# A decoder step on one core: the front in three spans instead of two

## The chip, the cores and the metric

The kernel runs on one core of a Trainium2 chip. The metric is the device time of one execution in microseconds; lower is better. An execution is one inference step of a one-layer decoder over 1024 prompt tokens and 32 sample tokens (8 sequences of 4).

## What is computed

For every token, with a shift, a scale and a gate made from the conditioning `c` (the modulation):

```python
mod = silu(c) @ w_ada + b_ada                 # six parts: sh1, sc1, g1, sh2, sc2, g2
n1 = rms_norm(x, norm1_w) * (1 + sc1) + sh1
h = n1 @ w_in                                 # 1024 x 8704
oa = hgrn(...)                                # gated linear recurrence, 4 heads, state 128 x 128
ob = merge(attention g for g in 3 groups)     # (window, dilation) = (128,1), (512,4), (2048,16), 4 heads each
x = x + g1 * ((sigmoid(ga) * (oa @ w_branch_a) + sigmoid(gb) * (ob @ w_branch_b)) @ w_out)
n2 = rms_norm(x, norm2_w) * (1 + sc2) + sh2
x = x + g2 * peer(n2)
# peer: q = n2 @ peer_wq, 8 heads; two rows of 128 key scores a head; the best 16 of the pairs;
#       sum over 8 x 16 picks of softmax * gelu(n2 . u[pick]) * v[pick], u and v of 16384 x 1024
```

A query of attention sees its own residue modulo the dilation, itself and the 128 before it. The recurrence and attention carry state from earlier tokens to later ones; everything else is per token. Everything is float32. The keys and values, the recurrent states and both `x` are outputs.

## The kernel before, in words

**The front and the experts.** All that comes before the picked experts is "the front". It is a sequence of phases, each a block of all engines with a barrier behind it: `norm_phase`, `project_phase` (h), `hgrn_phase`, `attention_phase`, `merge_phase`, `branch_phase`, `out_phase`, `norm_phase`, `query_phase` (scores). `front` in `build` (L2333) runs this sequence once for a span of tokens. There are two spans (L2262): `_p`, tokens 0 to 511, alone; and `_q`, tokens 512 to 1023 and the 32 samples, beside the experts. Ahead of both, `mod_phase` computes the modulation: 12 blocks of 512 columns of `w_ada`, 2 MB each, two slots.

**The parts.** The experts' work is cut into 528 parts (`Experts`, L1866). A part takes one pick of 256 (token, head) pairs: POOL gathers two tiles of 128 rows of 8 KB (u and v together, L2014), DVE takes the dot products (L2120), ACT the gelu and two diagonal matrices (L2146 to L2158), and PE adds the weighted v rows with four matmuls of 512 columns (L2201). A tile of 128 tokens has 64 parts; the samples have 16. Five parts have room in the ring. DVE also makes the picks of the next 16 parts from the stored scores (`pick`), so the parts of a tile can't start before that tile's `query_phase` has stored them.

**How they share the engines.** `Beside` (L1822) hands out parts by cost: each phase calls `beside.pe(us)`, `beside.dve(us)` and so on after a unit of its own work, and whenever `us * pace * rate` has added up to a whole part, that engine's share of the part is put there, in program order. The rate is 234 parts over 2011 units of cost (`FRONT_PARTS`, `FRONT_US`); the paces stand in `PACE`. `_p` has `Alone`, which hands out nothing. Between the spans stands `experts_start` (the first picks and the first gather), and behind `_q` `experts_rest` does parts 234 to 527.

**Projection.** `project_phase` goes through `w_in` in 17 blocks of 512 columns. 7 blocks give transposed columns (4 units of 128 columns, tokens streaming), 10 give rows (one unit a tile of 128 tokens, 512 columns streaming); 6 of these are q and k, where DVE applies norm and rotation before the store. In `_p` the weights are split by POOL into a high and a low part (L414, L415), and a product is three fp32r matmuls; a half block is 1 MB and there are two of them in flight. `_q` does plain float32 matmuls, each in two records of the trace, and needs no split. SP's order in both is: load of block n+1, then the stores of the units of block n.

**Attention.** `attention_tiles` lists 12 jobs of 128 queries a span: 4 of group 0, 4 of group 1 (one residue), 4 of group 2 (4 residues of 32 rows). A job has one or two tiles of 128 keys: 15 tiles in `_p`, 24 in `_q`. In `_q` two of the 24 (group, sequence) pairs of the samples' caches go with each job: SP loads 1 MB of keys and a broadcast of the queries, POOL multiplies (L1004), DVE reduces.

The lines the prediction speaks of: `mod_phase` L115; `project_phase` L331, its matmuls L489 and L492; L723 the end of a tile of the recurrence; L1004; L1091 the end of an attention job; `Beside`; `Experts`; L2262 to L2268.

Of the kernel before, what the change touches and what calls it, by code (L numbers as in the profile page):

```python
# [45 lines left out]
class Span:  # L46
# [9 lines left out]
    @property  # L56
    def tiles(self):
        out = [(k, P, self.first + k * P) for k in range(min(self.count, BLOCK) // P)]
        if self.samples:
            out.append((len(out), S_TOK, SEQ))  # L60
        return out
# [45 lines left out]
def wait_apart(eng, sem, value, done_sem, done_value):  # L107

    if not isinstance(value, int):
        value = eng.to_reg(value)  # L110
    eng.wait_ge(done_sem, done_value)
    eng.wait_ge(sem, value)

def mod_phase(nc, ph, const, x, dram):  # L115

    sb, psum, sem = ph.sb, ph.psum, ph.sem
    R = 1 + DEC_B
    N_BLOCKS = 6 * D // BLOCK
    c_rows = sb("c_rows", [R, D])  # L120
    silu_c = sb("silu_c", [R, D])
    c_t = sb("c_t", [P, DC, R])
    bias = sb("ada_bias", [R, 6 * D])
    w = sb("ada_w", [P, 2, DC, BLOCK])
    out = sb("mod_rows", [R, 2, BLOCK])
    c_psum = psum("c_psum", [P, DC, R])
    acc = psum("mod_acc", [R, 2, BLOCK])
    c_loaded, silu_done, c_turned, c_copied = sem("c_loaded"), sem("silu_done"), sem("c_turned"), sem("c_copied")
    w_loaded = [sem("ada_w0_loaded"), sem("ada_w1_loaded")]
    product_done, row_ready = sem("mod_product_done"), sem("mod_row_ready", START)  # L130
    stored = [sem("mod0_stored", START), sem("mod1_stored", START)]
    w_dram = x["w_ada"][0].rearrange("(c p) n -> p c n", p=P)
    block = ph.block()

    @block.sync
    def _(sp):
        sp.dma_start(c_rows[0:1, :], x["c_prompt"]).then_inc(c_loaded, 16)
        sp.dma_start(c_rows[1:R, :], x["c_sample"]).then_inc(c_loaded, 16)
        sp.dma_start(bias[:], x["b_ada"][0:1, :].broadcast_to([R, 6 * D])).then_inc(c_loaded, 16)
        for s in range(2):  # L140
            sp.dma_start(w[:, s], w_dram[:, :, s * BLOCK:(s + 1) * BLOCK]).then_inc(w_loaded[s], 16)
        with sp.Fori(1, N_BLOCKS // 2) as i:
            for s in range(2):
                sp.wait_ge(product_done, 2 * i + s - 1)
                sp.dma_start(w[:, s], w_dram[:, :, bass.ds((2 * i + s) * BLOCK, BLOCK)]).then_inc(w_loaded[s], 16)

    @block.scalar
    def _(act):
        act.wait_ge(c_loaded, 48)
        nc.scalar.activation(silu_c[:], c_rows[:], ACT.Silu).then_inc(silu_done, 1)  # L150
        with act.Fori(0, N_BLOCKS // 2) as i:
            for s in range(2):
                act.wait_ge(row_ready, 2 * i + s + 1 + START)
                act.dma_start(dram["mod"][:, bass.ds((2 * i + s) * BLOCK, BLOCK)], out[:, s, :]).then_inc(stored[s], 16)
        for s in range(2):
            act.wait_ge(stored[s], 16 * (N_BLOCKS // 2) + START)

    @block.tensor
    def _(pe):
        pe.wait_ge(silu_done, 1)  # L160
        for c in range(DC):
            ins = nc.tensor.transpose(c_psum[:, c, :], silu_c[:, c * P:(c + 1) * P], const["ident"][0:R, 0:R])
        ins.then_inc(c_turned, 1)
        pe.wait_ge(c_copied, 1)
        with pe.Fori(0, N_BLOCKS // 2) as i:
            for s in range(2):
                pe.wait_ge(w_loaded[s], 16 * i + 16)

                wait_apart(pe, row_ready, ((2 * i + s) - 1 if s else 2 * i) + START, c_copied, 1)
                for c in range(DC):  # L170
                    ins = nc.tensor.matmul(acc[:, s, :], c_t[:, c, :], w[:, s, c, :], start=(c == 0), stop=(c == DC - 1))
                ins.then_inc(product_done, 1)

    @block.vector
    def _(dve):
        dve.wait_ge(c_turned, 1)
        nc.vector.tensor_copy(c_t[:], c_psum[:]).then_inc(c_copied, 1)
        with dve.Fori(0, N_BLOCKS // 2) as i:
            for s in range(2):
                dve.wait_ge(product_done, 2 * i + s + 1)  # L180
                dve.wait_ge(stored[s], 16 * i + START)
                nc.vector.tensor_tensor(out[:, s, :], acc[:, s, :], bias[:, bass.ds((2 * i + s) * BLOCK, BLOCK)],
                                        ALU.add).then_inc(row_ready, 1)
# [687 lines left out]
M_OWN, M_BEFORE, M_FOUR, M_FOUR_BEFORE = range(4)  # L871
RES = 4

def attention_tiles(span):

    def window(n):
        return lambda t: [(slice(0, P), t[n * P:(n + 1) * P, :])]

    def stream(r, n):
        return lambda t: [(slice(0, P), t[0:SEQ, :].rearrange("(i r) c -> r i c", r=GROUPS[1][1])[r][n * P:(n + 1) * P])]

    def four(m, n):
        return lambda t: [(slice(e * S_TOK, (e + 1) * S_TOK),
                           t[0:SEQ, :].rearrange("(i r) c -> r i c", r=GROUPS[2][1])[m * RES + e][n * S_TOK:(n + 1) * S_TOK])
                          for e in range(RES)]

    b = span.first // BLOCK
    out = []  # L890
    for n, _, at in span.full:
        m = at // P
        out.append((0, window(m), [(window(m), M_OWN)] + ([(window(m - 1), M_BEFORE)] if m else [])))
    for r in range(GROUPS[1][1]):
        out.append((1, stream(r, b), [(stream(r, b), M_OWN)] + ([(stream(r, b - 1), M_BEFORE)] if b else [])))
    for m in range(GROUPS[2][1] // RES):
        out.append((2, four(m, b), [(four(m, b), M_FOUR)] + ([(four(m, b - 1), M_FOUR_BEFORE)] if b else [])))
    return out

def attention_phase(nc, ph, span, beside, const, consts, dram, caches, s_t):

    sb, psum, sem = ph.sb, ph.psum, ph.sem
    jobs = attention_tiles(span)
    N = len(jobs)
    E = max(len(keys) for _, _, keys in jobs)
# [3 lines left out]
    q_t, k_t = sb("q_t", [P, HEADS, P]), sb("k_t", [P, HEADS, E, P])  # L910
    masked = sb("masked", [P, 2, HEADS, E, P])
# [3 lines left out]
    masks = sb("att_masks", [P, 4, P])  # L915
    turned = psum("att_turned", [P, RING_T, HEADS, P])
    scores = psum("att_scores", [P, HEADS, E, P])
# [16 lines left out]
    parts_of = lambda j: 4 if jobs[j][0] == 2 else 1  # L934
    qk_landed = lambda j: 16 * sum(parts_of(i) * (1 + len(jobs[i][2])) for i in range(j % 2, j + 1, 2))
    v_landed = lambda j: 16 * sum(parts_of(i) * len(jobs[i][2]) for i in range(j % 2, j + 1, 2))
    result_landed = lambda j: 16 * sum(parts_of(i) for i in range(j % 2, j + 1, 2))

    @block.sync
    def _(sp):  # L940
        qk, rows = dram["qk"], dram["h_r"]

        def load_keys(j):
            if j >= N:
                return
            g, queries, keys = jobs[j]
            s = j % 2
            at_least(sp, scores_done, j - 1)
            for at, src in queries(qk[:, g * WIDTH:(g + 1) * WIDTH]):
                sp.dma_start(q_raw[at, s, :], src).then_inc(qk_in[s], 16)  # L950
            for e, (of_key, _) in enumerate(keys):
                for at, src in of_key(qk[:, NQ + g * WIDTH:NQ + (g + 1) * WIDTH]):
                    sp.dma_start(k_raw[at, s, e, :], src).then_inc(qk_in[s], 16)

        def load_values(j):
            if j >= N:
                return
            g, _, keys = jobs[j]
            s = j % 2
            at_least(sp, summed_done, j - 1)  # L960
            for e, (of_key, _) in enumerate(keys):
                for at, src in of_key(rows[:, R_V + g * WIDTH:R_V + (g + 1) * WIDTH]):
# [13 lines left out]
        sp.dma_start(masks[:].rearrange("p a b -> p (a b)"), consts["att_masks"]).then_inc(masks_in, 16)  # L976
# [5 lines left out]
        for j in range(N):  # L982
            g, queries, _ = jobs[j]
# [4 lines left out]
            for at, dst in queries(dram["att"][g]):  # L988
# [3 lines left out]
        for s in range(2):  # L992
            sp.wait_ge(stored[s], result_landed(N - 2 + s))
# [14 lines left out]
    def _(pe):  # L1008
# [3 lines left out]
        def turn(srcs):  # L1012
            at_least(pe, turned_copied, turns[0] - RING_T + 1)
            for h in range(HEADS):
                ins = nc.tensor.transpose(turned[:, turns[0] % RING_T, h, :], srcs(h), ident[:])
# [3 lines left out]
        def score(j):  # L1019
            if j >= N:  # L1020
                return
            _, _, keys = jobs[j]
            s, k = j % 2, len(keys)
            pe.wait_ge(qk_in[s], qk_landed(j))
            turn(lambda h: q_raw[:, s, h * DH:(h + 1) * DH])
            for e in range(k):
                turn(lambda h: k_raw[:, s, e, h * DH:(h + 1) * DH])
            pe.wait_ge(turned_copied, turns[0])
            at_least(pe, masked_done, j)
            for h in range(HEADS):  # L1030
                ins = nc.tensor.matmul(scores[:, h, 0:k, :], q_t[:, h, :], k_t[:, h, 0:k, :], start=True, stop=True)
            ins.then_inc(scores_done, 1)

        def sum_values(j):
            _, _, keys = jobs[j]
            s, k = j % 2, len(keys)
            pe.wait_ge(probs_ready, j + 1)
            for e in range(k):
                turn(lambda h: masked[:, s, h, e, :])
# [3 lines left out]
            for h in range(HEADS):  # L1043
                for e in range(k):
                    ins = nc.tensor.matmul(summed[:, h, :], probs_t[:, h, e, :], v_raw[:, s, e, h * DH:(h + 1) * DH],
# [10 lines left out]
    def _(dve):  # L1056
# [4 lines left out]
        def mask(j):  # L1061
            if j >= N:
                return
            _, _, keys = jobs[j]
            s, k = j % 2, len(keys)
            dve.wait_ge(scores_done, j + 1)
            at_least(dve, summed_done, j - 1)
            for e, (_, which) in enumerate(keys):
                ins = nc.vector.tensor_tensor(masked[:, s, :, e, :], scores[:, :, e, :],
                                              masks[:, which:which + 1, :].broadcast_to([P, HEADS, P]), ALU.add)  # L1070
            ins.then_inc(masked_done, 1)
# [1336 lines left out]
```

## Time and profile before

| | |
|---|---|
| median of 3 runs | 5217.21 us (5217.03 to 5220.5) |
| the profiled execution | 5212.88 us |
| its span, first to last instruction | 5211.1 us |
| PE / DVE / POOL / ACT busy | 68% / 53% / 30% / 26% |
| mean granted TensorE clock | 0.787 |
| moved by DMA | 1473.84 MB, mean 283 GB/s |

The rows come from the profiled execution, whose own time is 1.8 us over its span and 4.3 us under the median.
### The profile page before, as it was taken

How to read it: one execution, taken by the hardware profiler on the slowest of the kernel's cores; microseconds unless marked ns; L12 is line 12 of the kernel's file. 1: busy time of each engine (PE TensorE's matmuls, PEld its weight loads, DVE VectorE, ACT ScalarE, POOL GpSimd, SP SyncE). 2: the span in 40 equal slices, each digit the busy share in tenths (PEclk: the TensorE clock that was granted, in tenths of full speed). 3: DMA queues.
4: the chain of work that ended last, by engine and by line, in shares of the span. 5: the costliest groups of instructions: out<-in, count | busy, mean ns of one | idle time of the engine just before them, and what ended most of it. 6: DMA issues, size and time to landing. Idle time of an engine off the chain costs nothing. (4 is left out here: it accounts for less than half of the span.)

```text
span 5211.1 us, 43611 instructions
## 1 busy us (share of the span) xinstructions
PE 3568.9 (68%) x13193; PEld 1872.3 (36%) x13193; DVE 2775.7 (53%) x7540; ACT 1363.1 (26%) x4585; POOL 1559.3 (30%) x1191
## 2 busy tenths in 40 slices
PE   6799776682899996764435677869655555555556
PEld 1678553561543364442212344546211111111111
DVE  1171333314355434657556665354677777777775
ACT  0121232002145323323222222032233332333332
POOL 0455000031211221115343332021344444444443
PEclk9899667885999997567766767879777777777778
DMA  6334124324777785568988999576899999999998
GB/s 220 132 126 142 44 79 130 115 74 162 271 271 282 282 301 202 214 230 324 346 314 332 421 392 356 196 253 228 338 427 413 418 426 413 413 413 410 426 420 356
DMA packets 428310, 1473.84 MB, mean 283 GB/s; under 512 B 40686, under 2 KB 166542, under 8 KB 292867
## 3 DMA queue, kind: packets, MB, share of 16 engines
q0 software_dynamic: 152064, 1107.36, 52.8%
q1 hardware_dynamic: 261428, 356.29, 20.4%
q10 hardware_dynamic: 14584, 7.43, 0.5%
q8 instruction: 103, 1.69, 0.1%
q14 instruction: 131, 1.07, 0.1%
HBM read 1403.58 MB, written 74.57 MB: 284 GB/s over the span
## 5 line engine op out<-in xcount | busy, mean ns | idle before, releaser
L2201 PE MATMUL expert_acc<-uv_ring,diag 128*64 128x512 f32 x4096 | 1390.0, 818 | 966.8 <-ACT diag L2146 915.5
L2014 POOL DMA_INDIRECT uv_ring<-in_peer_uv,pick_idx x1056 | 1176.7, 1114 | 2538.5 <-PE expert_acc L2201 2159.3
L2120 DVE SCALAR_TENSOR_TENSOR uv_ring<-uv_ring,n_pairs 128x1024 f32<-128x1024 f32 x1056 | 1279.1, 1226 | 411.4 <-DMA uv_ring<-in_peer_uv,pick_idx 410.7
L2201 PEld LDWEIGHTS expert_acc<-uv_ring,diag 128*64 128x64 f32 x4096 | 318.5, 172 | 1927.4 <-ACT diag L2146 1351.6
L2146 ACT ACTIVATE diag<-half_pattern,pick_weight 128x64 f32<-128x64 f32 x1024 | 298.7, 338 | 617.2 <-DVE pick_weight L2089 616.6
L2155 ACT ACTIVATE gelu_cube<-dots_now 128x2 f32<-128x2 f32 x528 | 106.1, 201 | 1084.2 <-DVE uv_ring L2120 1054.7
L492 PE MATMUL h_acc_q<-in_w_all_q,n_all_q 128*128 128x512 f32 (+1 forms) x800 | 354.4, 597 | 0.0
L2087 DVE SCALAR_TENSOR_TENSOR gelu_now<-gelu_tanh,dots_now 128x2 f32<-128x2 f32 x528 | 84.8, 161 | 386.1 <-ACT gelu_tanh L2158 316.8
L2158 ACT ACTIVATE gelu_tanh<-gelu_cube,dots_now 128x1 f32<-128x1 f32 x1056 | 253.1, 286 | 16.3
L489 PE MATMUL h_acc_q<-n_all_q,in_w_all_q 128*128 128x272 f32 x896 | 214.0, 398 | 16.4 <-DMA in_w_all_q<-in_w_in 16.4
L492 PEld LDWEIGHTS h_acc_q<-in_w_all_q,n_all_q 128*128 128x128 f32 (+1 forms) x800 | 135.5, 174 | 217.1 <-issue 217.0
L489 PEld LDWEIGHTS h_acc_q<-n_all_q,in_w_all_q 128*128 128x128 f32 x896 | 169.5, 191 | 71.3 <-issue 19.5
L1683 POOL CAST wq_hi_p<-wq_raw_p 128x1024 fp32r<-128x1024 f32 x16 | 16.6, 1037 | 592.5 <-DMA wq_raw_p<-in_peer_wq 584.1
L1004 POOL TENSOR_TENSOR q_broadcast_q<-past_keys_q,q_broadcast_q 128x2048 f32<-128x2048 f32 x24 | 107.9, 4500 | 180.1 <-DMA q_broadcast_q<-qk_rows_dram 180.0
L2156 ACT ACTIVATE gelu_cube<-gelu_cube,gelu_a 128x2 f32<-128x2 f32 x528 | 156.0, 296 | 17.2
L415 POOL TENSOR_TENSOR in_w_lo_p<-in_w_p,in_w_hi_p 128x2048 fp32r<-128x2048 f32 x34 | 156.1, 4592 | 2.7
L414 POOL CAST in_w_hi_p<-in_w_p 128x2048 fp32r<-128x2048 f32 x34 | 64.5, 1896 | 308.8 <-DMA in_w_p<-in_w_in 308.8
L492 PE MATMUL h_acc_p<-in_w_lo_p,n_hi_p 128*128 128x512 f32 x320 | 126.4, 395 | 15.7 <-DVE h_stage_p L472 15.2
L1716 PE MATMUL peer_q_acc_q<-n_all_q,wq_raw_q 128*128 128x272 f32 x512 | 127.0, 408 | 0.9 <-DMA wq_raw_q<-in_peer_wq 0.9
L492 PE MATMUL h_acc_p<-in_w_hi_p,n_hi_p 128*128 128x512 f32 x320 | 125.9, 393 | 0.0
L492 PE MATMUL h_acc_p<-in_w_hi_p,n_lo_p 128*128 128x512 f32 x320 | 125.8, 393 | 0.0
L442 ACT COPY h_stage_q<-h_acc_q 128x272 f32<-128x272 f32 (+2 forms) x76 | 33.3, 438 | 348.6 <-PE h_acc_q L489 212.6
(410 smaller groups left out, 5080.4 us busy)
## 6 DMA issues: line engine op xcount, KB each, us to landing
in_w_p<-in_w_in SPq DMA_DIRECT2D x34, 1024.0 KB, 7.7
in_w_all_q<-in_w_in SPq DMA_DIRECT2D x17, 2048.0 KB, 12.9
ada_w<-in_w_ada SPq DMA_DIRECT2D x12, 2048.0 KB, 8.0
q_broadcast_q<-qk_rows_dram SPq DMA_DIRECT2D x24, 1024.0 KB, 20.7
uv_ring<-in_peer_uv,pick_idx POOLq DMA_INDIRECT x1056, 14.7
past_keys_q<-in_cache_kv_g SPq DMA_DIRECT2D x16, 1024.0 KB, 17.7
past_rows_q<-in_cache_kv_g SPq DMA_DIRECT2D x16, 1024.0 KB, 19.4
score_pair<-scores SPq DMA_DIRECT2D x66, 128.0 KB, 6.9
```

Source lines behind the costliest of these rows:

```text
L415: nc.gpsimd.tensor_tensor(w_lo[:, n % 2, c], raw[:, half], w_hi[:, n % 2, c].bitcast(F32), ALU.subtract).then_inc(split_done, 1)
L489: ins = nc.tensor.matmul(acc[:, s, 0:k], w_part[:, b, c, at * P:(at + 1) * P], n_part[:, c, t0:t0 + k], start=start, stop=stop)
L492: ins = nc.tensor.matmul(acc[0:k, s, 0:WB], n_part[:, c, at * P:at * P + k], w_part[:, b, c, :], start=start, stop=stop)
L1004: nc.gpsimd.tensor_tensor(q_heads, keys, q_heads, ALU.mult).then_inc(prods_done, 1)
L1716: ins = nc.tensor.matmul(acc[:, v % SLOTS, 0:n], w_part[:, u % 2, c, :], n_part[:, c, t0:t0 + n], start=(c == 0 and e == 0), stop=(c == DC ...
L2014: pool.indirect_dma_start(self.ring[:, 2 * slot + s, :], None, self.x["peer_uv"][0], bass.IndirectOffsetOnAxis(ap=self.idx[:, q % 2, s, k: ...
L2120: ins = dve.scalar_tensor_tensor(out=row, in0=row, scalar=1.0, in1=self.n2[:, tile % 2, s if tile < LAST_TILE else 0, :], op0=ALU.mult, op ...
L2146: ins = act.activation(self.diag[:, part % DIAGS, s, 0:pattern.shape[1]], pattern[:], ACT.Copy, scale=self.weight[:, part % DIAGS, s:s + 1])
L2155: link(act.activation(cube, dots, ACT.Square))
L2156: link(act.activation(cube, cube, ACT.Identity, bias=self.const["gelu_a"][:], scale=GELU_B))
L2158: ins = act.activation(tanh[:, s:s + 1], cube[:, s:s + 1], ACT.Tanh, scale=self.dots[:, k, s:s + 1])
L2201: ins = pe.matmul(self.acc[s * 64:(s + 1) * 64, c, :], self.diag[:, part % DIAGS, s, :], rows, start=first, stop=last)
```

## The change

The front has three spans: `_p` of tokens 0 to 255, `_q` of 256 to 639, `_r` of 640 to 1023 with the samples. Only `_p` splits its weights.

- `mod_phase` becomes a class `Modulation` with 14 turns. Six turns (the products of blocks 0 to 5, the rows of 0 to 3 stored) run ahead of `_p`; the rest runs beside `project_phase` of `_p`, handed out by a `Beside` over 150 units of cost. The 8 products of a block go to four row groups of the accumulator; ACT copies them out, one matmul adds the four, DVE adds the bias. There are three slots for weights.
- `attention_jobs` makes jobs from pieces of rows of any residues: 6 jobs with 7 key tiles in `_p`, 11 with 22 in `_q`, 11 with 22 in `_r`. In group 1 of `_q` and `_r` a job has 96 queries, in group 2 four residues of 24 rows; in group 2 of `_p` eight of 16. Each piece is a transfer of its own. Masks are held by job, and one instruction masks all keys. The 24 cache pairs go three to a job.
- `experts_start` is gone. `Opening` runs inside `query_phase` of `_p`: behind head 2 the first picks and gather, behind heads 3 to 7 the parts 0-1, 2-6, 7-11, 12-17, 18-23. Ahead of these SP waits, after heads 2, 4 and 6, for the stored scores.
- `_q` hands out parts 24 to 113, `_r` 114 to 305; `experts_rest` does 306 to 527. Scores are loaded at part 2 of 16 for the next 16 (before: at 12 for the ones after), picks are made in parts 4 to 15 (before: 0 to 11).

```diff
-SPANS = (Span("_p", 0, 512, ((0, 512),), 512, False, True), Span("_q", 512, 544, ((0, 272), (272, 272)), 512, True, False))
+SPANS = (Span("_p", 0, 256, ((0, 256),), 512, False, True), Span("_q", 256, 384, ((0, 384),), 512, False, False),
+         Span("_r", 640, 416, ((0, 416),), 512, True, False))
-FRONT_PARTS = 234
-FRONT_US = 2011.0
+MOD_US = 150.0
+FRONT_PARTS = (114, 306)
+FRONT_US = (1035.7, 1623.1)
@@ Modulation
+    def pe(self, t):
...
+            for c in range(DC):
+                rows = slice(c % 4 * QUARTER, (c % 4 + 1) * QUARTER)
+                ins = pe.matmul(self.acc[rows, t % 2, :], self.c_t[:, c, :], self.w[:, t % MOD_SLOTS, c, :], start=(c < 4), stop=(c >= 4))
...
+            pe.matmul(self.sum[:, b % 2, :], self.fold[:, 0:MOD_ROWS], self.part[:, b % 2, :], start=True, stop=True).then_inc(self.sum_done, 1)
@@ attention_jobs
+            together = 1
+            while 2 * together <= r and 2 * together * (hi - lo) <= P and 2 * together * (hi - max(0, lo - N_BACK)) <= 2 * P:
+                together *= 2
+            sets = [(list(range(k, k + together)), lo, hi) for k in range(0, r, together)]
@@ query_phase
-    SLOTS = 2 if span.samples else 3
+    SLOTS = 2
...
+        def after(h):
+            if beside.reads_scores(h):
+                sp.wait_ge(stored[0], 16 * stores[0] * h)
+            beside.after_head("sp", h)
@@
+class Opening(Alone):
+    FROM = {3: 0, 4: 2, 5: 7, 6: 12, 7: 18, 8: 24}
...
+    def after_head(self, name, h):
+        if h == 2 and name in self.begin:
+            self.begin[name]()
+        if h in self.FROM:
+            for i in range(self.FROM[h], self.FROM[h + 1]):
+                self.turn[name](i)
@@ Experts
-        if i < N_PARTS and i % TOPK == 12:
+        if i < N_PARTS and i % TOPK == 2:
             for s in range(2):
-                self.load_scores(i // TOPK + 2, s)
+                self.load_scores(i // TOPK + 1, s)
...
-        if q + 1 < N_GROUPS and r < 12:
-            self.pick(q + 1, r // 6, r % 6)
+        if q + 1 < N_GROUPS and r >= 4:
+            self.pick(q + 1, (r - 4) // 6, (r - 4) % 6)
@@ build
-        front(SPANS[0], Alone(), False)
-        experts = Experts(nc, keep, bank, const, x, dram, y_p[0], y_s.rearrange("b t d -> (b t) d"))
-        phase(experts_start, "_start", True, experts)
-        beside = Beside(experts, FRONT_PARTS, FRONT_US)
-        front(SPANS[1], beside, True)
+        front(SPANS[0], Alone(), False, opening)
+        begun = Opening.FROM[PH]
+        for span, until, us in zip(SPANS[1:], FRONT_PARTS, FRONT_US):
+            beside = Beside(later[0], until, us, begun)
+            front(span, beside, True, None)
+            begun = until
```

## Rows read from the trace of the kernel before

**Rows 1.** Stretches, modulation and span _p, phase by phase; the last is `experts_start`.
```profile
2.00:109.00 107.00, 86.11 (x200) 18.19 (x200) 8.38 (x13) 2.34 (x2) 0.00 (x0) 1.00 0.71 240
109.00:146.00 37.00, 7.88 (x32) 6.28 (x32) 21.84 (x22) 6.95 (x13) 0.00 (x0) 0.51 0.30 99
146.00:558.00 412.00, 376.93 (x1632) 309.06 (x1632) 110.05 (x264) 60.51 (x260) 219.56 (x68) 0.97 0.37 130
560.00:723.00 163.00, 108.29 (x536) 90.71 (x536) 71.48 (x192) 47.31 (x57) 0.00 (x0) 0.51 0.10 27
723.00:828.00 105.00, 68.64 (x384) 58.87 (x384) 31.11 (x63) 44.88 (x139) 0.00 (x0) 0.74 0.45 138
829.00:858.00 29.00, 4.46 (x16) 2.86 (x16) 20.15 (x52) 0.85 (x4) 0.00 (x0) 0.50 0.33 110
858.00:1023.00 165.00, 123.40 (x416) 81.67 (x416) 51.85 (x78) 16.68 (x22) 0.00 (x0) 0.85 0.38 128
1023.00:1200.00 177.00, 135.92 (x656) 114.01 (x656) 29.07 (x64) 11.40 (x24) 53.99 (x32) 0.85 0.28 77
1200.00:1225.00 25.00, 0.00 (x0) 0.00 (x0) 19.00 (x82) 2.08 (x5) 0.81 (x1) 0.50 0.38 109
```
**Rows 2.** Stretches, span _q: norm, project, hgrn, attention, merge, branch to norm, query.
```profile
1225.00:1307.00 82.00, 18.95 (x64) 9.44 (x64) 40.66 (x91) 26.11 (x56) 13.98 (x14) 0.54 0.59 222
1307.00:2005.00 698.00, 683.27 (x2208) 336.06 (x2208) 309.60 (x1036) 232.37 (x796) 146.72 (x128) 0.99 0.76 277
2007.00:2326.00 319.00, 214.21 (x916) 133.35 (x916) 187.77 (x555) 104.49 (x250) 58.45 (x56) 0.60 0.59 210
2330.00:2714.00 384.00, 164.42 (x766) 91.17 (x768) 237.02 (x415) 100.83 (x339) 168.95 (x84) 0.72 0.88 325
2727.00:3195.00 468.00, 318.37 (x1253) 152.27 (x1253) 307.48 (x878) 113.01 (x456) 156.18 (x144) 0.68 0.95 381
3195.00:3440.00 245.00, 182.69 (x736) 124.52 (x736) 99.95 (x240) 55.83 (x130) 31.30 (x29) 0.84 0.69 240
3440.00:3679.00 239.00, 208.76 (x996) 151.19 (x992) 108.20 (x318) 63.63 (x182) 47.10 (x38) 0.91 0.67 227
```
**Rows 3.** Stretches, `experts_rest`: parts 234 on, and the last of them.
```profile
3679.00:5130.00 1451.00, 802.12 (x2248) 177.99 (x2248) 1070.25 (x3063) 449.90 (x1756) 634.85 (x564) 0.73 1.00 416
5130.00:5211.00 81.00, 60.04 (x128) 13.66 (x128) 41.72 (x87) 21.16 (x84) 24.41 (x22) 0.94 0.77 313
```
**Rows 4.** Waits between 3679 and 5130: total us, times, longest.
```profile
DVE uv_ring L2120 <- DMA uv_ring<-in_peer_uv,pick_idx: 230.4, 231, 6.7
```
**Rows 5.** Tile `in_w_p`: POOL's two instructions (ns), and its loads' time to landing.
```profile
L414 POOL CAST in_w_hi_p<-in_w_p x34: 1889/1896/1907, 151.5 to 526.5; 128x2048 fp32r<-128x2048 f32 x34
L415 POOL TENSOR_TENSOR in_w_lo_p<-in_w_p,in_w_hi_p x34: 4492/4601/4676, 153.5 to 528.4; 128x2048 fp32r<-128x2048 f32 x34
DMA to landing us min/median/max: 6.0/7.7/9.1
```
**Rows 6.** Timeline of SP's queue, loads of `in_w_p`: start us, us.
```profile
232.54 1.05 SPq L384 DMA_DIRECT2D in_w_p<-in_w_in  x2
254.30 1.24 SPq L384 DMA_DIRECT2D in_w_p<-in_w_in  x2
284.93 2.40 SPq L384 DMA_DIRECT2D in_w_p<-in_w_in  x2
```
**Rows 7.** Groups by line on PE, 1307 to 2005: count | busy us, mean ns | idle.
```profile
L492 PE MATMUL h_acc_q<-in_w_all_q,n_all_q 128*128 128x512 f32 (+1 forms) x800 | 354.4, 597 | 0.0
L489 PE MATMUL h_acc_q<-n_all_q,in_w_all_q 128*128 128x272 f32 x896 | 214.0, 398 | 16.4 <-DMA in_w_all_q<-in_w_in 16.4
L2201 PE MATMUL expert_acc<-uv_ring,diag 128*64 128x512 f32 x512 | 124.0, 605 | 0.0
```
**Rows 8.** Timeline of DVE, ends of two attention jobs with two key tiles.
```profile
754.86 0.69 DVE L1091 COPY att_result_p<-att_summed_p 128x512 f32<-128x512 f32 x1 [0.89 <-PE att_summed_p L1045]
763.31 0.69 DVE L1091 COPY att_result_p<-att_summed_p 128x512 f32<-128x512 f32 x1 [0.89 <-PE att_summed_p L1045]
```

More of the change, by code:

```diff
@@ L57, in tiles @@
     def tiles(self):
-        out = [(k, P, self.first + k * P) for k in range(min(self.count, BLOCK) // P)]
+        out = [(k, P, self.first + k * P) for k in range(self.count // P)]
         if self.samples:
@@ L868, in cached @@
     return rows.rearrange("h (j r) d -> j h r d", r=GROUPS[g][1])[:, :, 0:DEC_T, :]
[L871 to L897, printed above, removed]
-    return out
+N_BACK = P
@@ new lines, with count, widths, total @@
+@dataclass
+class Job:
+    group: int
+    queries: list
+    keys: list
+    mask: int = 0
+    @property
+    def count(self):
+        return sum(hi - lo for _, lo, hi in self.queries)
+    @property
+    def widths(self):
+        return [sum(hi - lo for _, lo, hi in tile) for tile in self.keys]
+    @property
+    def total(self):
+        return sum(self.widths)
+    @property
+    def starts(self):
+        return [sum(self.widths[:e]) for e in range(len(self.keys))]
+    def placed(self, pieces, table):
+        r = GROUPS[self.group][1]
+        streams = table[0:SEQ, :].rearrange("(i r) c -> r i c", r=r)
+        out, at = [], 0
+        for residue, lo, hi in pieces:
+            out.append((slice(at, at + hi - lo), streams[residue][lo:hi]))
+            at += hi - lo
+        return out
+    def open_to(self):
+        rows = lambda pieces: np.array([(residue, i) for residue, lo, hi in pieces for i in range(lo, hi)])
+        q, k = rows(self.queries), rows([piece for tile in self.keys for piece in tile])
+        back = q[:, None, 1] - k[None, :, 1]
+        return (q[:, None, 0] == k[None, :, 0]) & (back >= 0) & (back <= N_BACK)
@@ L1617, in query_phase, with heads @@
     block = ph.block()
-    def heads(query, norm, rest):
+    def heads(query, norm, rest, after):
         query(0, 0)
@@ L1694, in _ @@
         split(0)
-        heads(query, lambda h: None, rest)
+        heads(query, lambda h: None, rest, lambda h: beside.after_head("pool", h))
     @block.tensor
@@ L1739, in rest @@
                 beside.pe(C_S)
-        heads(query, norm, rest)
+        heads(query, norm, rest, lambda h: beside.after_head("pe", h))
     @block.vector
@@ L1775, in rest @@
                 beside.dve(C_S)
-        heads(query, norm, rest)
+        heads(query, norm, rest, lambda h: beside.after_head("dve", h))
     @block.scalar
@@ L1805, in rest @@
                 beside.act(C_S)
-        heads(query, norm, rest)
+        heads(query, norm, rest, lambda h: beside.after_head("act", h))
 class Alone:
@@ L2330, in build, with front @@
         consts_phase(nc, lambda name: nc.alloc_semaphore(name=name), const)
-        phase(mod_phase, "", False, const, x, dram)
-        def front(span, beside, busy):
+        def front(span, beside, busy, opening):
             T, N = span.count, len(span.tiles)
@@ L2372, in build @@
-        front(SPANS[0], Alone(), False)
-        experts = Experts(nc, keep, bank, const, x, dram, y_p[0], y_s.rearrange("b t d -> (b t) d"))
-        phase(experts_start, "_start", True, experts)
-        beside = Beside(experts, FRONT_PARTS, FRONT_US)
-        front(SPANS[1], beside, True)
-        assert all(n == FRONT_PARTS for n in beside.taken.values()), (beside.taken, beside.due)
-        phase(experts_rest, "_rest", True, experts, FRONT_PARTS)
+                with ExitStack() as last:
+                    if not busy:
+                        n_hi, n_lo = both(last, "n2", "right")
+                    with ExitStack() as rows:
+                        x1 = held(rows, "x1_held", [P, N, D], side="right")
+                        phase(out_phase, tag, busy, span, beside, const, x, dram, x_rows, mix, x1)
+                        late.close()
+                        if busy:
+                            n_hi, n_lo = both(last, "n2")
+                        phase(norm_phase, tag + "2", busy, span, beside, const, x["norm2_w"], dram["mod"], 3 * D, 4 * D, n_hi, n_lo, None, x1, n2_rows)
+                    phase(query_phase, tag, True, span, opening() if opening else beside, const, x, dram, n_hi, n_lo)
```

388 lines of the change are left out of this document (231 added, 157 removed).

## The prediction

> **What bounds the kernel now.** I read the stretches phase by phase first. `experts_rest` runs with the DMA engines 1.00 busy at 416 GB/s; its 564 gathers are 282 parts in 1451 us, **5.15 us a part** [rows 3], and DVE waits there 231 times for a gather to land [rows 4]. So a part left for the end costs 5.15 us, whatever the other engines do. The first span is the other extreme: 1223 us from the modulation to `experts_start`, the DMA engines 0.10 to 0.71 busy, and not one part summed [rows 1]. The second span, 2454 us, lies between, with 234 parts: its projection is PE's (683 of 698 us busy, DMA 0.76), its attention and merge are nearly DMA's (0.88 and 0.95) [rows 2]. The parts of a tile can't run before its scores are stored, and 234 is close to the 256 parts of the first span's 512 tokens. The change raises it: 24 parts beside the first span, 90 beside the second, 192 beside the third, 306 in all against 234.
>
> **What is won** is clear: 72 fewer parts at the end, 72 x 5.15 = 370 us. The end goes from 1532 us [rows 3] to 1162 us. The change is faster if the front, now 3679 us, stays under 4049 us. So the sum is of the front. Margin for a part beside front work: from below 1.94 us, what 64 parts cost PE in the projection (124.0 us [rows 7]); from above the 5.15 us of a busy DMA. Where a phase is a chain of short steps (recurrence, attention, branches) I take 4.0: four tiles of recurrence with the samples and 28 parts take 319 us against 163 for four tiles alone [rows 1, 2], which leaves 156 us; 28 parts at 4.0 leave 44 us for the samples' tile, about one tile alone (163/4).
>
> **Span _p, 256 tokens.**
> - Modulation: 12 blocks took 107 us with the DMA engines 0.71 busy, so 0.71 x 107 / 12 = 6.3 us of transfer a block [rows 1]. Six blocks are loaded ahead: 6 x 6.3 + some 7 us of start = 45 us; 54 (half of 107) is the upper end, 38 the lower. The other six hide in the projection.
> - Norm: DVE's 21.8 us halve: 37 - 11 = 26 us.
> - **Projection: the step that decides most.** PE's 376.9 us for 17 blocks [rows 1] are 22.2 us a block, the period of the loads (254.30 - 232.54 = 21.8 us [rows 6]). With half the tokens PE needs 11.1 us, but the weights are as many. SP asks for a block's two halves when the block two before it has been stored. Then: landing 6.0 us, POOL's two splits 2 x (1.9 + 4.6) = 13.0 us [rows 5], PE 11.1, copy and store 1.5. This loop of 31.6 us carries two blocks: 15.8 a block. The q and k blocks store later, the load behind the first of them comes 284.93 - 254.30 = 30.6 us after the last, 8.9 late [rows 6]; 6 blocks at (31.6 + 8.9) / 2 = 20.2, 11 at 15.8: 295 us, with start and end 300. From below POOL alone: 17 x 13.0 + 14 = 235 us. From above: PE now idles some 5 us in each block. Head by head `query_phase` _p shows what that does: PE 136 of 177 us busy at a granted clock of 0.85, where the projection had 0.97 [rows 1]. At 1.2 GHz throughout PE needs 22.2 us a block, each loop 11.1 more: 17 x 5.5 = 94, so 394 us. [...]
> - Recurrence 163 / 2 plus a share of its start: 90. Attention: 6 jobs of 12, 105 / 2 plus start and small pieces: 60. Merge 18. Branch to norm: PE's 123 us halve, the rest stays: 165 - 62 = 103.
> - Query: without parts 177 us, PE 136, POOL's split 54 [rows 1]; half the tokens leave about 115, so some 43 for heads 0 to 2. Then the first picks, which were 25 us alone, now stand on DVE between heads 2 and 3, with head 4's copies behind them. 24 gathers at 5.15 are 123 us, and about 15 us of heads is not under them: 205 us (below 166, picks and gathers hidden by each other's heads; above 115 + 25 + 123 = 263).
> - Gaps between phases 10.
> Sum: 45 + 26 + 300 + 90 + 60 + 18 + 103 + 205 + 10 = **857 us** for what took 1225.
>
> **Span _q, 384 tokens, 90 parts.** PE's own work in the projection was 683.3 - 124.0 = 559.3 us for 800 records of 512 columns and 896 of 272 [rows 2, 7], 0.856 ns a column. Now 448 records of 384 and 480 of 512: 417,800 columns, 358 us. 31 parts at 1.94 = 60, start and stalls 10: **428**. `Beside` gives the parts by cost: 90 / 1035.7 a unit. Norm 55 (82 for five tiles). Recurrence: three tiles 125 + 11.7 parts x 4.0 = 172. Attention: a job of two key tiles takes 8.5 us alone [rows 8]; 11 jobs and the start 106, plus 20.6 parts, bounded by 146 and 212: 182. Its small pieces and odd widths I cost at nothing, under the jobs before. Merge 22 + 7.8 x 4.0 = 50 (53). Branch to norm 165 x 0.77 + 7.2 x 4.0 = 155. Query: 239 us had PE's own 172 [rows 2]; 118 + 17 for parts, at the same filling 155. Gaps 25. Sum: 55 + 428 + 172 + 182 + 50 + 155 + 155 + 25 = **1222 us**.
>
> **Span _r, 416 tokens, 192 parts.** Projection: 448 records of 416 and 640 of 512 columns, 440 us, plus 51.8 x 1.94 = 100, plus 15: 555. Norm 72. Recurrence 319 less a tile with its parts (55) = 264. Attention: the 24 cache pairs stay; 28 parts for 30, so 384 - 12 = 372. Three pairs a job crowd its first 8 jobs, the other three have none; I cost that at nothing, POOL's 169 us of 384 being the cover. Merge was DMA's at 0.95 with 72 parts; 58 now, 468 - 14 x 5.15 = 396, less 19 for the missing tile: 377. Branch to norm 245 x 4/5 = 200. Query 187. Gaps 32. Sum: 72 + 555 + 264 + 372 + 377 + 200 + 187 + 32 = **2059 us**.
>
> **Total.** 857 + 1222 + 2059 = 4138 us of front (459 more), 1162 us of end: 5300 us of span. That is 89 above the span before; beside the median of 5217 it is **5306 us**, 1.7% slower. The third reading of `w_in`, `peer_wq` and the rest, three starts of every phase instead of two, and 256 tokens that move from three fp32r matmuls (376.9 us / 1632 = 0.231 us for 512 columns, 1.35 ns a column for three [rows 1]) to plain float32 (2 x 0.856 = 1.71 ns) eat more than 370 us.
>
> **Rivals.**
> 1. *Faster: cover.* Where I charge a part 4.0 us in the short-step phases, it goes into idle time at PE's 1.94. That concerns 47 parts in _q and 33 in _r (recurrence, branches): 80 x 2.06 = 165 us less. With the first projection at POOL's 235 us (65 less), 5306 - 230 = **5076 us**. It decides once these savings pass 89 us. For it: DMA is only 0.59 busy in the recurrence, and _q carries fewer parts per microsecond than the old span. Against: 4.0 came out of the recurrence itself.
> 2. *Much slower: clock and late weights.* The first projection at 1.2 GHz (94 more), `query_phase` _p at its upper end (58 more), at 5306 + 152 = **5458 us**. For it: the clock of 0.85 after short bursts. Against: the projection's six modulation turns fill some gaps.
> 3. *The opening doesn't open.* The waits for stored scores on SP hold up the loads of `peer_wq` queued behind them, and a gather that lands late holds DVE, hence PE. Then the 24 parts cost their whole 123 us and the 25 too, 5364 us; a milder form of 2, told apart by the length of that phase.
> 4. *No change*: half of rival 1, near 5217.
>
> **Chances.** Forecast (5225 to 5400, rival 3 in it) 0.58; rival 1 0.24; rival 2 0.10; rival 4 0.08. A measurement of this kernel can tell about 0.2% from no change. Faster 0.24, same 0.08, slower 0.68. The range goes down to 5130, which takes in the weaker half of rival 1, and up to 5430.
>
> **What would show it.** Right: the loads of `in_w_p` 16 us apart (20 in q and k) with PE's clock under 0.95 there; `experts_rest` near 1162 us at 5.15 a part; the front near 4140 us. The first span above 900 us speaks for rival 2. Wrong, if the second span takes under 1130 us with 90 parts (rival 1), if a part at the end costs other than 5.15 us, or if the third span's attention grows over 400 us because three pairs a job serialise on POOL and SP.

## The result, and the profile after

The changed kernel takes **5459.17 us** (median of 4, 5454.54 to 5471.64) against 5217.12: a ratio of 1.0469, 95% interval 1.0449 to 1.0489. It is slower, as forecast, but by 242 us and not by 89, and outside the range given.

The profiled execution has a span of 5456.7 us. Its stretches, phase by phase, in the view and with the columns of [rows 1 to 3]; the first span:

```profile
2.00:54.00 52.00, 25.25 (x114) 5.41 (x114) 4.48 (x10) 5.85 (x8) 0.00 (x0) 0.86 0.81 287
54.00:79.00 25.00, 3.93 (x16) 3.13 (x16) 11.89 (x12) 4.06 (x7) 0.00 (x0) 0.50 0.28 105
79.00:411.00 332.00, 230.54 (x1262) 189.46 (x1262) 69.05 (x139) 35.90 (x150) 217.83 (x68) 0.84 0.49 168
411.00:501.00 90.00, 54.24 (x268) 45.30 (x268) 36.52 (x100) 23.76 (x29) 0.00 (x0) 0.50 0.09 25
501.00:573.00 72.00, 37.68 (x184) 32.50 (x184) 14.95 (x31) 22.55 (x69) 0.00 (x0) 0.64 0.36 100
573.00:591.00 18.00, 2.23 (x8) 1.44 (x8) 10.17 (x26) 0.43 (x2) 0.00 (x0) 0.50 0.29 90
591.00:691.00 100.00, 64.50 (x272) 53.73 (x272) 28.80 (x52) 10.38 (x16) 0.00 (x0) 0.81 0.48 158
691.00:950.00 259.00, 136.54 (x696) 93.12 (x696) 125.64 (x385) 57.95 (x181) 110.84 (x82) 0.72 0.71 259
...
```

Then the second span (seven phases from norm to query), the third (seven more) and the end:

```profile
950.00:989.00 39.00, 10.51 (x40) 5.26 (x40) 16.13 (x28) 12.71 (x26) 4.45 (x4) 0.59 0.51 185
989.00:1422.00 433.00, 416.16 (x1176) 189.42 (x1176) 157.62 (x541) 118.81 (x418) 72.25 (x62) 0.98 0.74 268
1422.00:1588.00 166.00, 109.86 (x498) 70.60 (x498) 97.52 (x270) 58.64 (x121) 22.82 (x24) 0.59 0.49 177
1588.00:1782.00 194.00, 142.87 (x652) 82.86 (x652) 110.13 (x293) 75.90 (x275) 49.73 (x42) 0.77 0.83 294
1782.00:1839.00 57.00, 23.78 (x68) 6.95 (x68) 42.28 (x121) 11.44 (x47) 15.38 (x14) 0.64 0.81 305
1839.00:2003.00 164.00, 111.67 (x408) 70.47 (x408) 62.09 (x144) 32.08 (x75) 16.52 (x16) 0.83 0.63 222
2003.00:2175.00 172.00, 139.96 (x536) 83.59 (x536) 55.92 (x153) 40.59 (x94) 22.83 (x18) 0.89 0.57 184
2175.00:2235.00 60.00, 18.18 (x72) 8.02 (x72) 33.01 (x74) 23.60 (x52) 11.10 (x10) 0.65 0.69 256
2235.00:2799.00 564.00, 540.07 (x1496) 215.18 (x1496) 247.56 (x824) 182.44 (x620) 112.35 (x102) 0.98 0.76 283
2799.00:3056.00 257.00, 167.02 (x742) 101.89 (x742) 158.04 (x474) 84.54 (x205) 46.78 (x46) 0.63 0.63 222
3056.00:3472.00 416.00, 162.93 (x716) 90.30 (x716) 251.53 (x410) 92.16 (x325) 172.88 (x82) 0.70 0.83 297
3472.00:3859.00 387.00, 271.13 (x1129) 143.72 (x1129) 235.78 (x666) 88.99 (x359) 127.29 (x114) 0.68 0.94 375
3859.00:4078.00 219.00, 147.15 (x520) 83.54 (x520) 86.52 (x202) 48.20 (x116) 25.86 (x26) 0.83 0.71 244
4078.00:4277.00 199.00, 165.48 (x640) 90.61 (x640) 81.54 (x236) 52.15 (x136) 36.69 (x28) 0.88 0.65 217
...
```

These stretches run from barrier to barrier, so the gaps that the prediction listed apart are inside them. The end is 5456 - 4277 = 1179 us. Set beside the forecast:

| | before | forecast | after | after - forecast |
|---|---|---|---|---|
| first span with modulation and start | 1225 | 857 | 950 | +93 |
| second span | | 1222 | 1225 | +3 |
| third span | | 2059 | 2102 | +43 |
| all of the front | 3679 | 4138 | 4277 | +139 |
| end | 1532 | 1162 | 1179 | +17 |

What to see in the rows: the terms worked out from matmul columns stand (second projection 428 forecast, 433 measured; third 555 and 564), and so does the recurrence with parts at 4.0 us (172 and 166; 264 and 257). Four terms are off by more than the small ones around them: the first projection (forecast 300, measured 332), the query phase with the opening (205, 259), the third attention (372, 416) and the end (1162, 1179). The experiments take these one by one, and then the third span as such.

### The profile page after: what moved, and what is told of

The parts are those of the page before. It is cut to its first block and busy times, and to the rows that moved or that the text cites. A ratio compares the mean times of both kernels' runs of the same rounds, so it can differ in the third digit from the quotient of the medians.

```text
span 5456.7 us, 44389 instructions
## 1 busy us (share of the span) xinstructions
PE 3633.8 (67%) x13313; PEld 1813.1 (33%) x13313; DVE 2781.8 (51%) x7576; ACT 1439.3 (26%) x4723; POOL 1573.3 (29%) x1191
## 5 line engine op out<-in xcount | busy, mean ns | idle before, releaser
L559 PE MATMUL h_acc_r<-in_w_all_r,n_all_r 128*128 128x512 f32 (+1 forms) x640 | 283.5, 597 | 0.0
L2308 ACT ACTIVATE gelu_tanh<-gelu_cube,dots_now 128x1 f32<-128x1 f32 x1056 | 253.1, 286 | 15.8
L559 PE MATMUL h_acc_q<-in_w_all_q,n_all_q 128*128 128x512 f32 x480 | 210.8, 596 | 0.0
L556 PE MATMUL h_acc_r<-n_all_r,in_w_all_r 128*128 128x416 f32 x448 | 163.1, 521 | 20.5 <-DMA in_w_all_r<-in_w_in 20.5
L559 PEld LDWEIGHTS h_acc_r<-in_w_all_r,n_all_r 128*128 128x128 f32 (+1 forms) x640 | 105.7, 170 | 177.3 <-issue 177.3
L556 PE MATMUL h_acc_q<-n_all_q,in_w_all_q 128*128 128x384 f32 x448 | 149.6, 493 | 17.7 <-DMA in_w_all_q<-in_w_in 17.7
L1127 POOL TENSOR_TENSOR q_broadcast_r<-past_keys_r,q_broadcast_r 128x2048 f32<-128x2048 f32 x24 | 108.7, 4528 | 178.0 <-DMA q_broadcast_r<-qk_rows_dram 177.9
L559 PEld LDWEIGHTS h_acc_q<-in_w_all_q,n_all_q 128*128 128x128 f32 x480 | 89.7, 190 | 120.8 <-issue 120.8
L556 PEld LDWEIGHTS h_acc_r<-n_all_r,in_w_all_r 128*128 128x128 f32 x448 | 84.3, 192 | 102.1 <-issue 80.7
L556 PEld LDWEIGHTS h_acc_q<-n_all_q,in_w_all_q 128*128 128x128 f32 x448 | 84.7, 192 | 85.5 <-DMA in_w_all_q<-in_w_in 18.6
L559 PE MATMUL h_acc_p<-in_w_lo_p,n_hi_p 128*128 128x512 f32 x160 | 70.2, 438 | 61.9 <-POOL in_w_lo_p L482 61.9
```

The lines of the kernel that those rows point to most:

```text
L556: ins = nc.tensor.matmul(acc[:, s, 0:k], w_part[:, b, c, at * P:(at + 1) * P], n_part[:, c, t0:t0 + k], start=start, stop=stop)
L559: ins = nc.tensor.matmul(acc[0:k, s, 0:WB], n_part[:, c, at * P:at * P + k], w_part[:, b, c, :], start=start, stop=stop)
L1127: nc.gpsimd.tensor_tensor(q_heads, keys, q_heads, ALU.mult).then_inc(prods_done, 1)
L2308: ins = act.activation(tanh[:, s:s + 1], cube[:, s:s + 1], ACT.Tanh, scale=self.dots[:, k, s:s + 1])
```

## The experiments

Each experiment is one edit of the changed kernel. Times are medians; the kernel before took 5212 to 5220 us beside them. Phase times are from barrier to barrier of each run's profile.

### The two old spans, all else as changed

```diff
-SPANS = (Span("_p", 0, 256, ((0, 256),), 512, False, True), Span("_q", 256, 384, ((0, 384),), 512, False, False),
-         Span("_r", 640, 416, ((0, 416),), 512, True, False))
+SPANS = (Span("_p", 0, 512, ((0, 512),), 512, False, True), Span("_q", 512, 544, ((0, 272), (272, 272)), 512, True, False))
-FRONT_PARTS = (114, 306)
-FRONT_US = (1035.7, 1623.1)
+FRONT_PARTS = (234,)
+FRONT_US = (2011.0,)
```

> The changed kernel with the two old spans (512 and 544 tokens; 234 parts by the end of the second); the new modulation, attention jobs and opening stay. Theory A (the third span itself is the loss: every phase starts once more, weights are read once more, 256 tokens leave the split products): the loss turns into a small gain. Against the kernel before: modulation 55 less, first projection 10 more for the modulation beside it, query phase with 24 parts 295 for 202, second span 210 instead of 234 parts at 4.0 us, 96 less: near 5170 us. Theory B (the opening, the modulation beside the projection or the new attention code is the loss): at least 5300 us.

Measured: **5181.39 us**, ratio to before 0.992 (0.9902 to 0.9938). Modulation 51 us (before 107), projection 432 (414), query phase 294 (179 and 23 for the start), second span 2355 (2456), end 1556 (1530). Theory A holds; only the projection came out 18 us longer where 10 was expected. All of the loss, and more, is in the spans; the other parts of the change together gain 39 us on the kernel before, which took 5220 us beside this run. One number wasn't expected: the end has the same 293 gathered parts as before and takes 26 us more.

### The moved picks

Two spans again, by the edit above; from the second group of 16 parts on, the scores are loaded and the picks made where the kernel before has them.

```diff
-        if i < N_PARTS and i % TOPK == 2:
-            for s in range(2):
-                self.load_scores(i // TOPK + 1, s)
+        if i == 2:
+            for s in range(2):
+                self.load_scores(1, s)
+        if i < N_PARTS and i % TOPK == 12:
+            for s in range(2):
+                self.load_scores(i // TOPK + 2, s)
...
-        if q + 1 < N_GROUPS and r >= 4:
-            self.pick(q + 1, (r - 4) // 6, (r - 4) % 6)
+        r -= 0 if q else 4
+        if q + 1 < N_GROUPS and 0 <= r < 12:
+            self.pick(q + 1, r // 6, r % 6)
...
```

ACT's exponentials for the picks move with them in the same way.

> The two spans of the run before with new modulation and opening, but from the second group of 16 parts on the scores are loaded and the picks made where the kernel before has them (load at 12, picks in parts 0 to 11). Theory (the moved picks come so late that the gather of the next group's first part waits for them, which made the end 1556 us for 293 parts where it was 1530): the end comes back to 1530, total 5155 us. Rival (the end's 26 us are scatter between runs or belong to the gathers): 5180 us.

Measured: **5143.77 us**, ratio 0.9869 (0.9849 to 0.9889), the fastest kernel of this study. The end is 1529 us again and the second span 2343 instead of 2355. The waits of the changed kernel between 4277 and 5376 us show where the time goes (total us, times, longest):

```profile
POOL uv_ring L2164 <- PE expert_acc L2351: 352.3, 125, 13.2
...
DVE uv_ring L2270 <- DMA uv_ring<-in_peer_uv,pick_idx: 184.6, 188, 5.1
POOL uv_ring L2164 <- DVE pick_idx L2213: 173.1, 12, 19.2
...
```

Twelve times, about once a group of 16 parts, POOL stands up to 19.2 us before a gather because DVE hasn't made the index. With two spans and the moved picks there are 18 such waits in the end, between 3634 and 5190 us:

```profile
POOL uv_ring L2164 <- DVE pick_idx L2213: 260.0, 18, 20.8
```

In the kernel before and in this run the end has no such wait. The index now comes in DVE's turn for part 14 of 16, and POOL's turn for the gather of the next group's first part is the one of part 15; with room for five parts in the ring POOL often gets there before DVE. What is lost is transfer time in the one stage that has none to spare: 1179 us for 221 parts are 5.34 us a part, against 1530 / 293 = 5.22.

### Opening taken out

```diff
...
-        front(SPANS[0], Alone(), False, opening)
-        begun = Opening.FROM[PH]
+        front(SPANS[0], Alone(), False, None)
+        opening()
+        phase(experts_start, "_start", True, later[0])
+        begun = 0
```

> The changed kernel with the opening taken out: the first picks and the first gather in a phase of their own behind the first span, as in the kernel before, and parts 0 to 113 all beside the second span. Theory A (parts bunched behind heads are dear, 259 us of query phase): query phase 259 to about 130, plus 25 for the start, second span longer by 24 parts at 1.94 to 4.0 us (47 to 96): 5400 to 5450 us. Rival (the opening pays, the parts would cost as much later): 5460 us or more.

Measured: **5432.15 us** (ratio 1.0416), 27 us less than with the opening. The query phase falls from 259 to 134 us, the start takes 23, and the second span, with the 24 parts more, grows from 1225 to 1296. So the 24 parts cost 259 - 134 - 23 = 102 us behind the heads (4.3 each) and 71 us (3.0 each) spread over the span. SP's queue in the changed kernel's query phase shows what is late (start us, us):

```profile
750.87 2.37 SPq L1774 DMA_DIRECT2D scores<-score_stage_p  x4
753.28 1.08 SPq L2085 DMA_DIRECT2D score_pair<-scores  x2
...
757.93 1.71 SPq L1754 DMA_DIRECT2D wq_raw_p<-in_peer_wq  x2
...
787.96 3.00 SPq L1774 DMA_DIRECT2D scores<-score_stage_p  x4
791.00 5.63 SPq L1754 DMA_DIRECT2D wq_raw_p<-in_peer_wq  x2
...
```

After 757.93 the next `peer_wq` load is issued at 791.00, for SP has the scores' stores of head 3 to issue first, and DVE, which copies these scores, makes the first picks. SP waited 113.1 us in this phase for `score_stage_p`, and PE 68.6 us for POOL's split of weights that came late. Without the opening PE's wait for the split is still 43.4 us, so the queue shows in 25 of the 102 us; how the rest divides between the picks, the gathers and the parts' own work no run separates.

The same edit with the two spans and the old picks:

> The two spans with the old picks of 5144 us, without the opening: 24 parts go from the query phase of the first span to the second span. At 3.8 us a part in both places it makes no difference: query phase 296 to 180, start 25, second span 91 longer, 5144 us. If bunched parts are dear, as they were with 256 tokens, it is 20 to 30 us less; if the opening fills idle time, 30 or more longer.

Measured: **5167.72 us**, ratio 0.9902 (0.9885 to 0.9919): 24 us *longer* than with the opening. No difference was expected, or 30 us and more if the opening fills idle time. With 512 tokens the opening costs 296 - 184 - 23 = 89 us, and the second span without its 24 parts is 2343 instead of 2447, 104 less. So the opening loses 27 us with heads of 256 tokens and gains 24 with heads of 512. Most of the turn isn't behind the heads, where the 24 parts cost 102 and 89 us: it is what they would cost later, 71 us (3.0 each) beside the second span of 384 tokens and 104 us (4.3 each) beside that of 544, which carries 210 or 234 parts in place of 90 or 114. Why heads of 512 take them 13 us cheaper wasn't tested, and the two pairs of runs also differ in where the later picks are made.

### The first projection

Two edits. First, the first span in plain float32, with nothing for POOL to split:

```diff
-SPANS = (Span("_p", 0, 256, ((0, 256),), 512, False, True), ...
+SPANS = (Span("_p", 0, 256, ((0, 256),), 512, False, False), ...
```

> The changed kernel with the first span in plain float32, so no split on POOL. Theory (with 256 tokens the loop landing, split, matmuls, store sets the pace of the first projection, 332 us): a block is 14.0 us of PE, 17 of them and 15 of start 253 us, the query phase some 10 longer, total near 5395 us. Rival (the modulation's turns or the clock hold the projection): 310 us or more for that phase, 5440 us or more.

Second, the split kept, but four buffers for half blocks and loads two blocks ahead:

```diff
-        raw = sb("in_w", [P, 2, HALF, WB])
+        raw = sb("in_w", [P, 4, HALF, WB])
...
-                at_least(sp, split_done, 2 * n + half - 1)
-                sp.dma_start(raw[:, half], w_dram[:, half * HALF:(half + 1) * HALF, c0:c0 + WB]).then_inc(raw_in[half], 16)
+                k = (2 * n + half) % 4
+                at_least(sp, split_done, 2 * n + half - 3)
+                sp.dma_start(raw[:, k], w_dram[:, half * HALF:(half + 1) * HALF, c0:c0 + WB]).then_inc(raw_in[k], 16)
...
-            load(n + 1)
+            load(n + 2 if span.split else n + 1)
...
```

POOL's side takes the same four buffers, and block 1 is loaded ahead of the loop.

> The changed kernel with four buffers for half blocks of raw weights in the first projection and the load two blocks ahead, so that neither landing nor store stands in the loop. Theory (the loop landing, split, matmuls, store over two blocks sets 332 us): POOL's 13.0 or PE's 11 to 13 us a block remain, 235 to 260 us, total 5375 us. Rival (POOL's splits, delayed by the other engines, or TensorE's lower clock set it): 310 us or more, 5440 us.

Measured: plain **5362.74 us** (1.0275), projection 268; four halves **5393.89 us** (1.0369), projection 275, a little over the 235 to 260 expected and far from the 310 of its rival. The projection of the plain and then of the four-halves kernel, as stretches:

```profile
74.00:341.00 267.00, 255.19 (x878) 150.40 (x878) 31.86 (x139) 35.95 (x150) 0.00 (x0) 0.98 0.60 208
...
```

```profile
80.00:355.00 275.00, 219.42 (x1262) 179.85 (x1262) 90.74 (x140) 36.03 (x150) 218.65 (x68) 0.91 0.58 202
...
```

In the changed kernel POOL's splits take the same 218 us, yet the phase is 332 us long with TensorE's clock at 0.84. With the loads ahead of the loop it is 275 at 0.91; without splits PE is 255 of 267 us busy at 0.98. So the loop of landing, split, matmuls and store set the pace, as the prediction had it, and the granted clock was lower the more PE waited in it. The loop was longer than worked out: loads of the changed kernel,

```profile
144.73 1.27 SPq L451 DMA_DIRECT2D in_w_p<-in_w_in  x2
...
161.12 3.92 SPq L451 DMA_DIRECT2D in_w_p<-in_w_in  x2
...
227.76 1.30 SPq L451 DMA_DIRECT2D in_w_p<-in_w_in  x2
...
251.99 1.04 SPq L451 DMA_DIRECT2D in_w_p<-in_w_in  x2
...
297.67 0.98 SPq L451 DMA_DIRECT2D in_w_p<-in_w_in  x2
...
```

are 16.4 us apart (144.73 to 161.12) where 15.8 was forecast. From 161.12 to 297.67 lie the six periods of the q and k blocks, 16.5 to 26.0 us long and 22.8 on average, where it was 20.2. PE's own work was longer too: the projection's matmuls were busy 213.8 us in the changed kernel, 12.6 a block and not the 11.1 of the forecast, and 200.9 us with four halves. The plain kernel is also faster in the query phase (237 for 259 us), where 10 us more were expected; without the split there is no wait for it.

### The modulation all ahead

```diff
-MOD_FIRST = 4
+MOD_FIRST = 12
```

> The changed kernel with all 12 blocks of the modulation ahead of the first norm. Theory (the six turns beside the first projection cost it little, since they fill gaps of a loop that POOL, SP and the landing set): modulation 52 to about 85, projection 332 to about 320, total 20 longer, 5480 us. Rival (the turns' waits on SP are what makes 332 of the 300 forecast): projection 300 or less, total 5455 us or less.

Measured: **5489.28 us** (1.0533). Modulation 91 us, projection 327 instead of 332. So six turns beside the projection cost 5 us there and save 39: this part of the change is good, and isn't what made the projection 332 us long.

### The cache pairs over all jobs

```diff
-    of_job = lambda j: range(j * per_job, min((j + 1) * per_job, len(pairs)))
+    of_job = lambda j: range(j * len(pairs) // N, (j + 1) * len(pairs) // N)
```

> The changed kernel with the 24 cache pairs spread over all 11 attention jobs of the last span (two or three a job) instead of three in each of the first 8. Theory (three pairs a job serialise on load, product, reduce, with the gathers idle meanwhile, and the last three jobs have none to hide): that phase 417 to about 385, total near 5428 us. Rival (the phase is bound by the transfers' sum whatever their order): 417 stays, 5459 us.

Measured: **5422.44 us** (1.0389), the third attention 378 us for 416. This run's stretch, beside the changed kernel's row for 3056 to 3472 above:

```profile
3062.00:3440.00 378.00, 158.97 (x716) 86.61 (x716) 234.14 (x410) 92.64 (x325) 167.96 (x82) 0.69 0.90 327
...
```

SP's waits in that phase (total us, times, longest), of this run:

```profile
SPq L1094 <- DVE scores_t_r L1207: 139.5, 22, 14.9
SPq L1112 <- DVE att_result_r L1210: 14.5, 1, 14.5
...
```

and of the changed kernel:

```profile
SPq L1094 <- DVE scores_t_r L1207: 184.8, 22, 18.1
SPq L1112 <- DVE att_result_r L1210: 56.6, 4, 17.5
...
```

The phase is 38 us shorter, and the DMA share rises from 0.83 to 0.90. With three pairs a job SP waits longer for DVE to free the pair buffers (184.8 us against 139.5) and then for the results (56.6 against 14.5). The instructions and the bytes are the same.

### Fewer parts beside the third span

```diff
-FRONT_PARTS = (114, 306)
+FRONT_PARTS = (114, 258)
```

> The changed kernel with 258 instead of 306 parts done by the end of the third span, so 48 more at the end. It measures what a part beside the front costs there. At 4.0 us a part against 5.3 at the end: 48 x 1.3 = 62 longer, 5520 us. At 1.94 us a part: 160 longer, 5620 us. At 5.3 (the third span is bound by the transfers): 5459 us.

Measured: **5534.77 us** (1.0609), 76 longer. The third span falls from 2102 to 1932 us: 170 / 48 = **3.5 us a part**. The end grows from 1179 to 1427: 248 / 48 = 5.2. The two stretches, of this run and of the changed kernel:

```profile
2174.00:4106.00 1932.00, 1386.16 (x4931) 729.93 (x4931) 914.09 (x2356) 484.52 (x1499) 432.81 (x312) 0.78 0.71 256
```

```profile
2175.00:4277.00 2102.00, 1471.96 (x5315) 733.26 (x5315) 1093.99 (x2886) 572.09 (x1813) 532.95 (x408) 0.79 0.77 284
```

So a part moved to the front saves 1.6 to 1.7 us on the whole. Expected were 62 us longer at 4.0 us a part and 160 at 1.94; it was 76.

### Three mends together, with three spans

First span plain, pairs even, opening out; the edits are those above. The picks stay where the change put them.

> The three spans with the three mends together: first span plain, cache pairs even, no opening. Theory A (the rest of the loss is the third span's own: phases started and weights read once more, 72 parts that cost 3.5 us beside the front and 5.2 at the end): the savings add up, 97 + 37 + 27, total 5298 us, still slower than the kernel before. Rival (the three spans are worth it once these faults are gone): 5215 us or less.

Measured: **5311.20 us**, ratio 1.0175 (1.0156 to 1.0193). The savings nearly add up (148 of 161 us), and three spans still lose. Beside the two spans without the opening (5168 us): the front takes 4136 us against 3635, 501 more. Of these the 72 parts are 72 x 3.5 = 252 us. The remaining 249 us are what a third span costs of its own, with this first span and these jobs; the moved picks are in them too (they cost 12 us beside the second of two spans). The end gives back 1532 - 1178 = 354. Three spans with the old picks weren't run. By what the picks cost with two spans, 38 us in all, that kernel would take some 5275 us, an estimate, still over the kernel before.

## Where the prediction was right, and where it failed

**The direction and its reason stand.** More time goes into the front than 72 parts save at the end. A part at the end costs 5.2 us, by the 48 moved there (248 us) and by the end with two spans against that with three (1556 - 1179 = 377 us for 72), near the 5.15 read from [rows 3]; the second and third projections, the recurrence and the merge came within 15 us each; and of a part's price between 1.94 and 5.15, the 4.0 taken was near what the runs show (3.5 beside the third span, 3.0 beside the second). The kernel with three mends takes 5311 us where the forecast was 5306; that is close in part by luck, for it has a plain first projection and no opening, which the sum did not have.

**What failed are four terms of the sum**, 147 of the 156 us by which it was short. The prediction had named two of the signs: a first span above 900 us (950) and a third attention above 400 us (416).
- *"24 gathers at 5.15 are 123 us, and about 15 us of heads is not under them: 205 us."* It was 259, close to the upper end worked out (263). I let the gathers run under the heads. They didn't: with the opening taken out the heads alone take 134 us and the start 23, and the parts came on top with 102. The trace shows SP's stores of scores, the `peer_wq` loads behind them and DVE's picks in turn; that this order is the cause of all of it is argued.
- *"6 blocks at 20.2, 11 at 15.8."* 332 us and not 300. The loop was right (four halves: 275; plain: 268), its parts were priced as in the kernel before. The q and k blocks took 22.8 us and not 20.2, 16 us for the six. PE took 12.6 us a block and not 11.1, at a granted clock of 0.84; in a loop that has PE once for two blocks that is 17 x 1.5 / 2 = 13 us, an estimate which overlaps with the 16. The phase ended nearer to the middle of 300 to 394 than to either end. The Trainium skill ("TensorE: Matmul & The Clock Gate", "HAM oscillation — how this bites in real kernels") says that a tile whose compute is shorter than the DMA wait for the next slice of data restarts throttled every time. Here the wait is for the landing and POOL's split of the weights; the trace agrees in direction, 0.97 before and 0.84 with 256 tokens.
- *"Three pairs a job crowd its first 8 jobs ...; I cost that at nothing, POOL's 169 us of 384 being the cover."* 38 of the 44 us are this (416, and 378 with the pairs even). A POOL busy share says nothing of the order in which SP can refill two buffers.
- The move of the picks had no term at all, and the end took 1179 us and not 1162. The move costs 0.1 us a part at the end (two spans: 1556 against 1529 us for 293 parts) and 12 us beside the second span. The sum did not ask which gather needs the index.

**Rivals.** Rival 1 (cover, 5076) is out: the recurrence, priced at 4.0 a part, came within 7 us of its forecast in both spans, the branches came 9 and 19 us over theirs, and the second span took 1225 us where 1130 would have spoken for cover. Rival 2 named the right two phases and somewhat over half of their size; the whole came to 5459, its number, by luck: 86 us of it lie in these phases where it had 152, and the rest in attention, the end and small terms. Rival 4's time doesn't follow from its words: half of rival 1's 230 us off 5306 is 5191 and not 5217; nothing hangs on it. Rival 3 has the length of the query phase, 259 us for its 263, and SP does hold up `peer_wq`.

**Still open.** How much of the projection's 332 us is the clock alone wasn't separated: both edits that raised the clock also took away the wait. PE's busy time there differs by 12.9 us between the changed kernel and four halves (213.8 and 200.9), for the same matmuls. The small transfers of jobs with odd pieces weren't tested by themselves; the second span's attention came 12 us over the forecast.

## What to carry to other kernels

Work moved beside other work is worth the difference of its prices in the two places, here 5.2 less 3.5 us a part, and that must pay for everything the new cut repeats; measure the price by moving some of it back. When a loop over weights is given fewer tokens, redo the loop's sum with all that doesn't shrink (landing, split, store) and ask for which step the loads queue. A change in several parts should be taken apart: here two spans with the shorter modulation, the opening and the old picks take 5144 us, 1.3% less than the kernel before, while the whole change took 4.7% more.

## What the runs showed that was not expected

- An opening of 24 parts lost 27 us with three spans and gained 24 us with two, mostly because the parts would have cost 3.0 us each later in the one and 4.3 in the other.
- Twelve waits of POOL for an index, 173.1 us in total in the end of the changed kernel, cost it only some 20 to 26 us (0.09 a part from the two runs with two spans, 0.12 from 5.34 against 5.22, for 221 parts). That DVE and PE go on with what the five slots hold would explain it; it wasn't tested.
- In the first span of 256 tokens plain float32 beat three fp32r matmuls with a split by 64 us in the projection and 22 us in the query phase, though PE was busy longer in the projection (255 us against 231). Against the split with four halves the gain in the projection was only 7 us: what it saved was the loop's waits.
